# Eight token tiles of a prefix contraction fed as high and low halves, and two levels of a masked matrix put in place by ScalarE

**Trace summary.** One profiled execution on the slowest core, in us unless ns is written; L12 is line 12 of the kernel. 1 busy time (PEld: TensorE's weight loads), 2 busy tenths in 40 slices (PEclk: granted clock), 3 DMA queues, 4 the chain that ended last, 5 costly groups with the idle time before them and its releaser, 6 DMA issues.

```text
span 487.0 us, 8957 instructions; the slowest of 8 cores (483.2 to 487.0 us)
## 1 busy us (share of the span) xinstructions
PE 469.6 (96%) x3462; PEld 434.5 (89%) x3462; DVE 331.1 (68%) x659; ACT 264.7 (54%) x535; POOL 40.7 (8%) x78
## 2 busy tenths in 40 slices
PE   3899999999999999999999999999999999999897
PEld 2669988888997998889997999999999999999796
DVE  2467658747778569678859887777777744444693
ACT  3694566575856752237659554554445544444561
POOL 0007000000006035402000000000000000101000
PEclk9989999999999989999999999999999999999999
DMA  7999777475623532314753555555555555555331
GB/s 216 324 314 286 240 222 214 134 212 134 184 84 120 157 109 87 129 45 132 229 172 129 166 180 175 174 180 199 182 176 174 182 186 188 180 174 176 127 132 46
DMA packets 27642, 83.63 MB, mean 172 GB/s; under 512 B 3488, under 2 KB 5824, under 8 KB 27600
## 3 DMA queue, kind: packets, MB, share of 16 engines
q1 hardware_dynamic: 26960, 82.06, 54.1%
q0 software_dynamic: 640, 1.00, 0.8%
HBM read 81.69 MB, written 1.47 MB: 171 GB/s over the span
## 4 chain that ended last, share of the span: by engine, by line
PE 84%; DVE 6%; ACT 3%; DMA 3%; SPq 2%; issue 2%; DVEq 0%; ACTq 0%
PE ps L2039 53%; PE ps L2102 8%; PE ps L2152 6%; PE ps L2142 4%; PE ps L2069 2%; PE ps L2177 2%; DMA xk_raw<-in_x_tok 2%; PE ps L2018 2%; PE ps L2001 1%; DVE wl L1521 1%; DMA w_raw<-in_w 1%; DVE mix L1600 1%; SPq L939 1%; PE ps L2123 1%; PE ps L2248 1%
## 5 line engine op out<-in xcount | busy, mean ns | idle before, releaser
L1521 DVE TENSOR_TENSOR wl<-w_raw,wh 128x1024 fp32r<-128x1024 f32 x100 | 123.3, 1234 | 73.2 <-ACT wh L1112 72.9
L2039 PE MATMUL ps<-xh,wh 128*128 128x264 f32 (+1 forms) x576 | 166.0, 288 | 0.1
L2039 PE MATMUL ps<-xl,wh 128*128 128x264 f32 (+1 forms) x576 | 164.2, 285 | 0.0
L2039 PE MATMUL ps<-xh,wl 128*128 128x264 f32 (+1 forms) x576 | 164.1, 285 | 0.0
L1112 ACT ACTIVATE wh<-w_raw 128x1024 fp32r<-128x1024 f32 x100 | 105.4, 1056 | 90.1 <-PE ps L2039 76.7
L2039 PEld LDWEIGHTS ps<-xh,wh 128*128 128x128 f32 x576 | 108.7, 189 | 0.8 <-DVE wl L1521 0.6
L2039 PEld LDWEIGHTS ps<-xl,wh 128*128 128x128 f32 x576 | 108.5, 188 | 0.3 <-issue 0.2
L2039 PEld LDWEIGHTS ps<-xh,wl 128*128 128x128 f32 x576 | 108.0, 188 | 0.0
L2102 PE MATMUL ps<-klw,xt_raw 128*128 128x272 f32 x224 | 55.4, 402 | 7.6 <-DMA xt_raw<-in_x_ch 7.6
L2102 PEld LDWEIGHTS ps<-klw,xt_raw 128*128 128x128 f32 x224 | 42.7, 195 | 16.8 <-issue 7.6
L2039 PE MATMUL ps<-gh,wh 128*128 128x264 f32 x176 | 50.1, 285 | 0.0
(11 more groups left out here) (272 smaller groups left out, 695.6 us busy)
## 6 DMA issues: line engine op xcount, KB each, us to landing
w_raw<-in_w SPq DMA_DIRECT2D x106, 512.0 KB, 3.4
xk_raw<-in_x_tok SPq DMA_DIRECT2D x14, 512.0 KB, 5.8
xk<-in_x_tok SPq DMA_DIRECT2D x28, 256.0 KB, 2.8
xt_raw<-in_x_ch SPq DMA_DIRECT2D x13, 512.0 KB, 3.7
kl_raw<-in_w_kl SPq DMA_DIRECT2D x2, 544.0 KB, 6.7
x<-in_x SPq DMA_DIRECT2D x2, 528.0 KB, 10.4
out_y<-x SPq DMA_DIRECT2D x8, 132.0 KB, 1.8
xt_raw<-in_x_ch SPq DMA_DIRECT2D x2, 256.0 KB, 7.0
```

The source lines that it names most:

```text
L1521: V.tensor_tensor(wl[s][:], w_raw[s], wh[(SPLIT_COUNT[n] - 1) % LARGE][:].bitcast(f32), ALU.subtract).then_inc(w_lo, 1)
L2039: mm = MM(out, w[a][:, at * P:at * P + P], o[b], start=(first and x_ == 0), stop=(last and x_ == 2), skip_group_check=True)
```

**Starting point.**

| what | value |
|---|---|
| time, median of 3 runs | 490.4 us (488.85 to 536.15) |
| profiled execution, its own time | 488.87 us |
| its span, slowest core (all cores) | 487.0 us (483.2 to 487.0) |
| TensorE busy | 469.6 us, 96% |
| VectorE busy | 331.1 us, 68% |
| ScalarE busy | 264.7 us, 54% |
| chain of waits: TensorE | 84% |
| chain: L2152, plain contraction | 6% |
| chain: L2142, contraction by halves | 4% |
| VectorE busy from 186 to 192 us, 198 to 205 us | 5.54 of 6.00 us, 5.13 of 7.00 us |

**Computes.**

```python
h_p = trunk_layer(x_prompt, ...)   # 2048 prompt tokens; a sample tile of 8 tokens per core beside them
# in trunk_layer:
z = rmsnorm(x, w_pre_mix) @ w_in
log_a = log_sigmoid(lr_g @ gla_gate_up + gla_gate_b) / 16
# gated linear recurrence of 8 heads, S is (32, 64) per head
#   S_t = diag(exp(log_a_t)) S_{t-1} + k_t^T v_t ,   o_t = q_t S_t
# inside a chunk, with G the running sum of log_a:
#   A[i, j] = sum_d q[i,d] k[j,d] exp(G[i,d] - G[j,d])   for j <= i
#   o = A v + (q exp(G)) S
# then sliding-window attention, w_out, norms, SwiGLU, per-layer embedding
```

**Change tried.** Tiles 6 to 13 of the second pass are fed as halves too (`SECOND`). Their high halves have two buffers of their own, laid over the halved keys of tiles 3 to 6 of the first pass; ScalarE's copy waits until the buffer's last reader is done (`token_high_free`). The keys' halves are those of the first pass. For both prompt tiles, levels 5 and 6 are no longer put into A by VectorE's predicated copies, but by plain copies of ScalarE, block by block: 4 for level 5, 2 for level 6 (`put_plain`), with a semaphore of their own, a_put. The waits that counted all 7 levels now count 5 and a_put.

```diff
+MASKED = 5
+PLAIN_PUTS = 2 * sum(1 << (LEVELS - 1 - l) for l in range(MASKED, LEVELS))
...
-HALVED = range(3, PRE)
-KEYS_EARLY = 6
+KEYS_HALVED, KEYS_EARLY = range(3, PRE), 6
+SECOND = [PRE + i for i in range(6, PRE)]
+HALVED = list(KEYS_HALVED) + SECOND
...
+        for s in range(2):
+            xkh.append(r(f"xkh_second{s}", [P, HALF], f32r, at_=early_at + s * KEYS_EARLY * GK * 4))
...
+        def token_high_free(n):
+            if n < len(KEYS_HALVED):
+                return 0 if n < XKH_RING else HALVED[n - XKH_RING] + 1
+            return PRE if n < len(KEYS_HALVED) + 2 else HALVED[n - 2] + 1
...
 ScalarE, token_halves(j):
-                if i >= XKH_RING:
-                    act.wait_ge(t_p2, j - XKH_RING + 1)
-                A_(xkh[i % XKH_RING][:], xk2[j % XK_RING][:], ACT.Copy).then_inc(a_xkh, 1)
+                wait(act, t_p2, token_high_free(i))
+                A_(token_high(i)[:], xk2[j % XK_RING][:], ACT.Copy).then_inc(a_xkh, 1)
...
+            def put_plain(t, l):
+                i, s = level_index(t, l), 1 << l
+                act.wait_ge(t_lev.sem, i + 1)
+                act.wait_ge(v_put.sem, v_put.at(t, 2 * MASKED))
+                for r_ in range(2):
+                    from_ = level_bank(r_, l, P).rearrange("p (h b s) -> p h b s", h=4, s=s)
+                    to = split_blocks(A_t[t][:, 4 * r_:4 * r_ + 4, :], l)
+                    for b in range(P // (2 * s)):
+                        left = slice(2 * s * b, 2 * s * b + s)
+                        A_(to[left, :, b, 1, :], from_[left, :, b, :], ACT.Copy).then_inc(a_put.sem, 1)
...
 ScalarE, prompt_tile(t, s):
                 elif s == 4:
                     lev(t, 6)
+                elif s == 5:
+                    put_plain(t, 5)
+                elif s == 6:
+                    put_plain(t, 6)
...
 VectorE, masked_queries(t):
+                if t not in (SMP, 0):
+                    dve.wait_ge(v_lev.sem, v_lev.at(t, 0))
 VectorE, prompt_tile(t, s):
                 elif s == 5:
                     decay(t, 6)
                     put_level(t, 4)
-                    put_level(t, 5)
                 elif s == 6:
-                    put_level(t, 6)
                     update(t)
...
 TensorE, level(t, l) with l == 0:
-                    wait(pe, v_put.sem, 0 if t == SMP else 2 * i if t == 0 else 2 * (i - 1))
+                    wait(pe, v_put.sem, v_put.at(t, 0))
+                    if t not in (SMP, 0):
+                        pe.wait_ge(a_put.sem, a_put.at(t - 1, PLAIN_PUTS - 2))
```

More of the change, by code:

```diff
@@ L641, in build @@
                for s, at in enumerate((0, KM * GK * 4, HALF * 4, KM * GK * 4 + HALF * 4))]
-        late_keys, late_at = len(HALVED) - KEYS_EARLY, oper_at + KM * GK * 4 + HB * GK * 4
+        late_keys, late_at = len(KEYS_HALVED) - KEYS_EARLY, oper_at + KM * GK * 4 + HB * GK * 4
         kth2 = nc.alloc_sbuf_tensor_at("kth2", [P, late_keys, GK], f32r, offset=late_at)
@@ L687, in build @@
         ktl1 = r("ktl1", [P, KEYS_EARLY, GK], f32r, at_=early_at + KEYS_EARLY * GK * 4)
+        for s in range(2):
+            xkh.append(r(f"xkh_second{s}", [P, HALF], f32r, at_=early_at + s * KEYS_EARLY * GK * 4))
+        assert HALF * 4 <= (SECOND[0] - PRE - KEYS_HALVED[0]) * GK * 4
         xk2 = [r(f"xk2_{s}", [P, HALF], at_=top + s * HALF * 4) for s in range(XK_FIXED)]
@@ L741, in build @@
         v_qm = Count(sem("v_qm"), 2, 2)
-        v_lev, v_put, v_um = Count(sem("v_lev"), 3 * L, 3 * LD), Count(sem("v_put"), 2 * L, 2 * LD), Count(sem("v_um"), 2, 2)
+        v_lev, v_put, v_um = Count(sem("v_lev"), 3 * L, 3 * LD), Count(sem("v_put"), 2 * MASKED, 2 * LD), Count(sem("v_um"), 2, 2)
+        a_put = Count(sem("a_put"), PLAIN_PUTS, 0)
         a_q, a_lev, a_eg = Count(sem("a_q"), 0, 3), Count(sem("a_lev"), L, LD), Count(sem("a_eg"), 3, 3)
@@ L778, in keys_of, with token_high, key_operands @@
             return slice(a_, b_), kth2[:, :, :], ktl2[:, :, :]
-        def key_operands(n):
+        def token_high(n):
+            if n < len(KEYS_HALVED):
+                return xkh[n % XKH_RING]
+            return xkh[XKH_RING + (n - len(KEYS_HALVED)) % 2]
+        def token_high_free(n):
+            if n < len(KEYS_HALVED):
+                return 0 if n < XKH_RING else HALVED[n - XKH_RING] + 1
+            return PRE if n < len(KEYS_HALVED) + 2 else HALVED[n - 2] + 1
+        def key_operands(i):
+            n = i - KEYS_HALVED[0]
             if n < KEYS_EARLY:
@@ L1669, in token_halves @@
                 dve.wait_ge(a_xkh, i + 1)
-                V.tensor_tensor(xkl[s][:], xk2[s][:], xkh[i % XKH_RING][:].bitcast(f32), ALU.subtract).then_inc(v_xkl, 1)
+                V.tensor_tensor(xkl[s][:], xk2[s][:], token_high(i)[:].bitcast(f32), ALU.subtract).then_inc(v_xkl, 1)
             def prefix_out(h):
@@ L1739, in put_level @@
                 if l:
-                    dve.wait_ge(v_put.sem, 2 * i)
+                    dve.wait_ge(v_put.sem, v_put.at(t, 2 * l))
                 else:
@@ L2007, in unit @@
                         if u.kind == "out" and g.m < 4:
-                            pe.wait_ge(v_put.sem, v_put.at(NT - 1, 2 * L))
+                            pe.wait_ge(v_put.sem, v_put.at(NT - 1, 2 * MASKED))
+                            pe.wait_ge(a_put.sem, a_put.at(NT - 1, PLAIN_PUTS))
                             pe.wait_ge(a_og, 1)
@@ L2138, in p2 @@
                     pe.wait_ge(v_xkl, n + 1)
-                    o, m = (xkh[n % XKH_RING], xkl[j % XK_RING]), key_operands(n)
+                    o, m = (token_high(n), xkl[j % XK_RING]), key_operands(i)
                     for c in range(HB):
@@ L2173, in level @@
                     else:
-                        pe.wait_ge(v_put.sem, 2 * (i - 2))
+                        pe.wait_ge(v_put.sem, v_put.at(t, 2 * (l - 2)))
+                        if l == 2:
+                            pe.wait_ge(a_put.sem, a_put.at(t - 1, PLAIN_PUTS))
                 for q in range(2):
@@ L2252, in out_gla @@
                 w = tw(t)
-                pe.wait_ge(v_put.sem, v_put.at(t, 2 * (LD if t == SMP else L)))
+                pe.wait_ge(v_put.sem, v_put.at(t, 2 * (LD if t == SMP else MASKED)))
+                if t != SMP:
+                    pe.wait_ge(a_put.sem, a_put.at(t, PLAIN_PUTS))
                 pe.wait_ge(p_qe.sem, p_qe.at(t, 1))
```

**After the run.** The kernel needs nearly the same time, 0.25% more.

The changed kernel takes 491.28 us (median of 20 runs), the kernel before 490.46 us (20 runs); the ratio is 1.0025, 95% interval 1.0014 to 1.0036. It is slower by about 1.2 us, and the forecast had been 1.0 us faster.

The account below looks back on a forecast made before the run. The prediction took TensorE, busy without a gap in the second pass of the prefix contraction, as the bound. From 489.6 us, -2.4 + 1.0 + 0.4 = -1.0 us gave about 488.6 us, range 486.0 to 491.2 us.

Parts of the forecast that it names:

- The saving on TensorE: Second pass of the prefix contraction: eight tiles fed as halves instead of plain save 8 x 0.30 = 2.4 us.
- About 1.0 us there, and 0.4 us of smaller ones: Second pass: TensorE waits about 1.0 us for the level 4 and 5 products, 0.4 us at the other steps.
- Both engines have idle time: Second pass: ScalarE and VectorE have idle time for each changed tile's copy (0.61 us) and subtraction (0.68 us); order counts.
- The last tile's level 6 and the states come behind the prefix's end, with room: End of the prefix: the last tile's level 6 and the states follow it with room; no loss counted in the sum.
- That by itself moves nothing: ScalarE's plain copies take eight predicated copies off VectorE, which is not on the path: no time change from that alone.

**Why the prediction was wrong.**

The kernel became 1.2 us slower (ratio 1.0025, interval 1.0014 to 1.0036) where 1.0 us faster, 488.6 us, was forecast.

**The main cause.** The eight subtractions that make the low halves hold VectorE when the next prompt tile's level products are due, and TensorE then waits for those products. With the subtractions alone left out and TensorE's work the same, the second pass took 22.33 us from TensorE's return to it after the first prompt tile's level 6 to the end of the last tile's level 6 ("the pass" in what follows); with them it took 25.69 us, and before the change 24.79 us. So they cost 3.36 us against a saving of 2.46 us, and the pass grew by 0.90 us. A second loss, of 1.23 us, came behind it: ScalarE's plain copies, waiting for the late VectorE, stood ahead of its copies of the finished prefix.

**The saving on TensorE: right.** Forecast was 8 x 0.30 = 2.4 us; without the subtractions the pass was 2.46 us shorter.

**"About 1.0 us there, and 0.4 us of smaller ones": the step that failed.** The mechanism, products in line behind a subtraction that waits for a contraction, was named; its size was not 1.4 but 3.36 us. Counted from the start of the pass, tile 10 begins at 12.78 us without the subtractions and at 14.43 us with them, and tile 12, which stands behind the products of levels 4 and 5, at 18.42 and 21.78 us. So 1.71 us were lost at these products, for which 1.0 us had been forecast, and 1.65 us ahead of them, where at most 0.4 us had been allowed. The estimate took one step, tile 10, by itself, with VectorE free at its start. In the profile the delay begins four tiles earlier: at 198.15 us VectorE has been idle 1.75 us for ScalarE's copy, which waits for tile 6 to leave TensorE. From there it is busy 18.0 of the 18.3 us to 216.4 us:

```profile
198.10:216.40 18.30, 16.07 (x145) 14.44 (x144) 18.04 (x38) 6.59 (x15) 6.26 (x8) 1.00 0.28 67
```

(The columns are the stretch, its length in us, and the busy time of TensorE, its weight loads, VectorE, ScalarE and GpSimd, then granted clock, DMA share and GB/s.) The level 0 product now starts at 198.76 us, inside GpSimd's write of the diagonal (198.26 to 200.60 us), and takes 2.12 us, against 0.41 us of the same operation when GpSimd is quiet; before the change it was done by 194.2 us, and the level 2 product, which met the end of the write, took 1.00 us. The delay is handed on, and the level 4 product starts at 210.21 us, 4.7 us later than before. TensorE's idle time directly ahead of level 4 was 1.34 us, near the 1.0 us forecast; what was missed is above all what had been lost before.

**Buffers or amount.** With six buffers for the high halves instead of two, made a step earlier, the pass took 24.42 us: 1.27 of the 3.36 us come from the two buffers and the place in the list. With two buffers, and the subtractions moved behind the tile's work, it took 24.93 us on the one core whose clock stayed full. The remaining 2.09 us are lost although the buffers are there: in the kernel with six, VectorE is busy 21.7 of the 24.4 us and from 198 us to the end of the pass without a wait to speak of, and one of its products still takes 2.12 us beside GpSimd's write. That its amount of work and this slowed product make up the 2.09 us is argued from the trace, and their shares were not separated. "Both engines have idle time" was true of the stretch's average only: VectorE was busy 17.9 of 24.8 us there before and 20.5 of 25.7 us after.

**"The last tile's level 6 and the states come behind the prefix's end, with room": wrong.** It was level 5, not 6. ScalarE's plain copies of the last tile's level 5 wait for VectorE's level 4, which was late (216.43 us), and they stand in ScalarE's list ahead of the copies of the finished prefix. Those began at 218.78 us instead of 215.11 us, and TensorE waited 0.96 us for the prefix's low halves. From the end of the pass to the first output unit it took 9.84 us, against 8.61 us before. With the copies of level 5 put behind the prefix copies, this stretch went back to 8.60 us. With the plain copies alone, and no halves in the second pass, it took 8.61 us, as before, since VectorE was on time: the 1.23 us arise from both parts together. The halves alone, with all levels on VectorE, gave 25.69 us in the pass and 8.60 us behind it.

**"That by itself moves nothing", of VectorE's relief by the plain copies: borne out in the trace.** The plain copies alone left the pass (24.78 us) and the stretch behind it (8.61 us) as they were. Their kernel timed 0.8 us faster than before (interval 0.2 to 1.3 us), which no stretch that was looked at explains. Likewise the two stretches of the changed kernel grew by 2.13 us together and the time by only 1.2 us; 0.9 us are not accounted for.

**What to carry to other kernels.**

Work taken off a saturated engine saves only as much as the engines that feed it can keep up with. An in-order engine must be looked at over the whole stretch and not at one step: one wait for a buffer moves everything behind it, here into GpSimd's time too. Before an operation is put into an engine's list, look at what stands behind it and when that is due; a copy that is free when its source is on time blocks the critical one behind it when the source is late. Leaving out the operation under suspicion while the consumer's work stays the same gives the cost and the true saving in a single run.

**What the runs showed of the hardware.**

A VectorE product of 128x256 f32 with two SBUF inputs took 0.41 us alone and 2.12 us when it began 0.50 us after GpSimd had begun its operation on 128x1024, which reads SBUF as well: GpSimd ended at 200.60 us, VectorE at 200.88 us. In the kernel before, a product begun 1.18 us into the same operation took 1.00 us and ended 0.28 us after it, and in the kernel with six buffers one begun 0.22 us into it took 2.12 us and ended 0.29 us after it: the end follows GpSimd's end, whatever the start. GpSimd's own operation took 2.34 us in the changed kernel and 1.90 us in the kernel before; in the changed kernel it had begun inside a VectorE subtraction. The Trainium skill, "SBUF — State Buffer", section "SBUF: two separate sides", says that the two engines share a port pair by an exclusive lock: a VectorE operation with two SBUF inputs contends for it with a GpSimd operation that reads SBUF, the one that starts first holds it for the whole instruction, and the other waits rather than shares. By that rule the product would end about 0.41 us after 200.60 us, at 201.0 us, an estimate with which the trace agrees to 0.13 us; no run here took GpSimd's operation away.

In the kernel with the low halves behind the tile's work, TensorE idled 1.87 us in the middle of the pass, and on seven of eight cores the granted clock then fell, on core 2 to 0.50, the lower of its two levels (1.2 GHz), from 205.1 to 208.4 us; this cost the pass 0.95 us (25.88 against 24.93 us on the core where it stayed at 1.00). The waits of the changed kernel, up to 1.34 us each, were followed by no such fall. If the wait brought the fall on, it cost half as much again as it lasted. That is likely, as no other kernel here had such a fall in the pass, but not shown: in the kernel before, the clock of core 1 was at 0.50 from 171 to 174 us as well, in a stretch (150 to 181 us) in which the profile counts TensorE as busy throughout.

An fp32r product of 128x128 by 128x256 went by every 0.119 us (2.86 us for 24), so that three of them cost 0.36 us; an f32 product cost 0.43 us (3.46 us for eight, at two records each).
